# Last projection of a gated trunk: samples' columns in a group of their own, more products on GpSimd, sums in two pieces, v's weights requested earlier

## What was changed

At the end: the sample columns of the last projection get a group of their own ("p_ws", 64 matmuls of 16 columns into one bank) ahead of the third tile, and two VectorE operations on all 128 columns at once in place of a pair after every group; the third tile's groups are 256 columns wide. The sum over a tile's squares is taken in two pieces (four after its sixth group, four after the next tile's first two groups) in the side bank. The root of a tile comes after the third add of the next one, not the fifth. GpSimd multiplies all of the first two tiles and three of eight of the third; the last tile is stored in three transfers. At the start: the request for v's weights waits for the landing of the first shift tile, and the wait for the fourth tile goes to the request after it.

```diff
--- before.py
+++ after.py
@@ -100,7 +100,12 @@
 
 def on_gpsimd(ti, kc):
 
-    return ti == 0 or (ti == 1 and kc < KC // 2)
+    return ti < 2 or kc >= KC - 3
+
+
+def stores(h, ti):
+
+    return ((0, 2), (2, 5), (5, 8)) if (h, ti) == (1, len(TILES[1]) - 1) else ((0, 4), (4, 8))
 
 
 def share(i, n, items):
@@ -333,16 +338,21 @@
                         mark("xw", l, h, j, ti)
             return
         for ti in range(len(tiles)):
+            if ti == last:
+                group("p_ws", (), ("xs",), (use("m", l, h, T_WO), use("m", l, h, T_WO + 1)))
+                mark("xs")
             for j in range(KC):
                 f = use("m", l, h, T_WO + j // 4)
                 group("p_wo", (l, h, j, ti), ("xw", l, h, j, ti), (f,))
                 mark("xw", l, h, j, ti)
                 self.squares(self.nl, 1, ti, (j,))
-                if ti and j < 4:
-                    self.sum_of(self.nl, 1, ti - 1, (2 * j, 2 * j + 1), "bank")
-            if ti:
-                marks(("ms", "rstd"), self.nl, 1, ti - 1)
-        self.sum_of(self.nl, 1, last, range(KC), "bank")
+                if j == 5:
+                    self.sum_of(self.nl, 1, ti, range(4), "side")
+                if ti and j < 2:
+                    self.sum_of(self.nl, 1, ti - 1, (2 * j + 4, 2 * j + 5), "side")
+                if ti and j == 2:
+                    marks(("ms", "rstd"), self.nl, 1, ti - 1)
+        self.sum_of(self.nl, 1, last, range(4, KC), "side")
         marks(("ms", "rstd"), self.nl, 1, last)
         for ti in range(len(tiles)):
             for kc in range(KC):
@@ -689,8 +699,8 @@
                             ada(*places["M%d" % u])
 
 
-                def out_group(j, ti):
-                    c0, n, n_p = tiles[ti]
+                def out_group(j, ti, n):
+                    c0 = tiles[ti][0]
                     w = slot("m", l, h, T_WO + j // 4)
                     bk = bank("p_wo", l, h, j, ti)
                     for kc in range(KC):
@@ -705,16 +715,26 @@
                             if q == 0:
                                 e.wait_ge(*at("mg", l, h, KC - 1, ti, 2))
                             for j in range(4 * q, 4 * q + 4):
-                                out_group(j, ti)
+                                out_group(j, ti, tiles[ti][1])
                     continue
                 for ti in range(len(tiles)):
                     e.wait_ge(*at("mg", l, h, KC - 1, ti, 2))
+                    if ti == len(tiles) - 1:
+                        bk = bank("p_ws")
+                        for j in range(KC):
+                            w = slot("m", l, h, T_WO + j // 4)
+                            for kc in range(KC):
+                                b = j % 4 * 8 + kc
+                                ins = e.matmul(bk[:, j * NS:(j + 1) * NS], w[:, b * 128:(b + 1) * 128], self.mg[:, kc, HALF:HW], start=kc == 0, stop=kc == KC - 1)
+                        ins.then_inc(S["p_ws"], 1)
                     for j in range(KC):
                         e.wait_ge(*landed("m", l, h, T_WO + j // 4))
-                        out_group(j, ti)
-                        if ti and j < 4:
-                            mean_square(nl, 1, ti - 1, (2 * j, 2 * j + 1), "bank")
-                mean_square(nl, 1, len(tiles) - 1, range(KC), "bank")
+                        out_group(j, ti, tiles[ti][2])
+                        if j == 5:
+                            mean_square(nl, 1, ti, range(4), "side")
+                        if ti and j < 2:
+                            mean_square(nl, 1, ti - 1, (2 * j + 4, 2 * j + 5), "side")
+                mean_square(nl, 1, len(tiles) - 1, range(4, KC), "side")
 
 
 
@@ -733,6 +753,8 @@
             q = tile(ring, kind, l, h, ti, kc)
             if l:
                 e.wait_ge(*at("xw", l - 1, h, kc, ti))
+                if (l, h) == (nl, 1) and n > n_p:
+                    e.wait_ge(*at("xs"))
             else:
                 e.wait_ge(S["x_in%d" % (2 * h + ti)], 32 if (h, ti) == (1, 2) else 16)
             e.activation(out=q[:, 0:n], in_=self.xT[:, kc, h * HALF + c0:h * HALF + c0 + n], func=AF.Square).then_inc(S[kind], 1)
@@ -843,8 +865,7 @@
                             square(nl, 1, ti, kc)
                         for kc in range(KC):
                             if on_gpsimd(ti, kc):
-                                if kc == 0:
-                                    e.wait_ge(*at("sq", nl, 1, ti, KC - 1))
+                                e.wait_ge(*at("sq", nl, 1, ti, KC - 1))
                                 c0, n, n_p = tiles[ti]
                                 x = self.xT[:, kc, HALF + c0:HALF + c0 + n]
                                 e.activation(out=x, in_=x, func=AF.Identity, bias=0.0, scale=self.col(O_FG + kc)).then_inc(S["xg"], 1)
@@ -886,7 +907,7 @@
             c0, n, n_p = TILES[h][ti]
             x, y, t = self.msb[:, 0:n], self.rstd[:, c0:c0 + n], self.nwb[:, 0:n]
             if piece == 0:
-                e.wait_ge(*(at("p_ms", l, h, ti) if ring == "side" and (l, h) != (0, 0) else at("p_sq", l, h, ti, KC - 1)))
+                e.wait_ge(*(at("p_sq", l, h, ti, KC - 1) if (l, h) in ((0, 0), (nl, 1)) else at("p_ms", l, h, ti)))
                 e.tensor_scalar(out=x, in0=got(ring, "p_ms", l, h, ti)[:, 0:n], scalar1=1.0 / D, scalar2=EPS,
                                 op0=ALU.mult, op1=ALU.add).then_inc(S["ms"], 1)
                 e.wait_ge(*at("ms", l, h, ti))
@@ -1211,7 +1232,7 @@
                     bk = got("bank", "p_wo", l, h, j, ti)
                     x0 = h * HALF + c0
                     e.wait_ge(*at("p_wo", l, h, j, ti))
-                    if n > n_p:
+                    if n > n_p and (l, h) != (nl - 1, 1):
                         if j >= 2:
                             e.wait_ge(*at("xw", l, h, j - 2, ti))
                         step(e.tensor_tensor(out=self.smp[:, j % 2, :], in0=bk[:, n_p:n], in1=self.modT[:, l % 2, 16 + j, 1:N1], op=ALU.mult), "d_samp")
@@ -1232,19 +1253,24 @@
                     e.wait_ge(*at("xw", l, h, KC - 1, last))
                     continue
                 for ti in range(len(tiles)):
+                    if ti == last:
+                        xs = self.xT[:, :, SEQ:SEQ + NS]
+                        e.wait_ge(*at("p_ws"))
+                        step(e.tensor_tensor(out=self.hs[:, :, :], in0=got("bank", "p_ws")[:, 0:KC * NS].rearrange("p (a b) -> p a b", a=KC),
+                                             in1=self.modT[:, l % 2, 16:24, 1:N1], op=ALU.mult), "d_samp")
+                        e.tensor_tensor(out=xs, in0=xs, in1=self.hs[:, :, :], op=ALU.add).then_inc(S["xs"], 1)
                     for j in range(KC):
                         add_out(j, ti)
-                        if ti and j == 4:
+                        if ti and j == 2:
                             for piece in range(3):
-                                root(nl, 1, ti - 1, "bank", piece)
+                                root(nl, 1, ti - 1, "side", piece)
+                e.wait_ge(*at("xs"))
                 e.wait_ge(*at("xw", l, h, KC - 1, last))
+                for piece in range(3):
+                    root(nl, 1, last, "side", piece)
                 for kc in range(KC):
-                    if not on_gpsimd(last - 1, kc):
-                        final(1, last - 1, kc)
-                for piece in range(3):
-                    root(nl, 1, last, "bank", piece)
-                for kc in range(KC):
-                    final(1, last, kc)
+                    if not on_gpsimd(last, kc):
+                        final(1, last, kc)
 
 
 
@@ -1256,6 +1282,8 @@
             if k == ("a", 0, 0):
                 e.wait_ge(S["x_in1"], 16)
             if k == ("m", 0, 0, T_V):
+                e.wait_ge(*self.landed("a", 0, 0))
+            if k == ("m", 0, 0, T_A):
                 e.wait_ge(S["wq_in3"], 16)
             src = d["wa"][k[1], k[2], :, :] if k[0] == "a" else d["wm"][k[1], k[3], :, :]
             e.dma_start(out=self.slots[f % NSLOT][:, :], in_=src).then_inc(self.w_in[f % NSLOT], 16)
@@ -1270,8 +1298,7 @@
         for ti, (c0, n, n_p) in enumerate(TILES[1]):
             for kc in range(KC):
                 if on_gpsimd(ti, kc):
-                    if kc == 0:
-                        e.wait_ge(*self.at("rstd", self.nl, 1, ti))
+                    e.wait_ge(*self.at("rstd", self.nl, 1, ti))
                     x = self.xT[:, kc, HALF + c0:HALF + c0 + n]
                     e.wait_ge(*self.at("xg", ti, kc))
                     e.tensor_tensor(out=x, in0=x, in1=self.rstd[:, c0:c0 + n], op=ALU.mult).then_inc(S["fg"], 1)
@@ -1326,9 +1353,9 @@
         for h in range(2):
             for ti, (c0, n, n_p) in enumerate(TILES[h]):
                 x0 = h * HALF + c0
-                for q in range(2):
-                    e.wait_ge(*at("fg" if h and on_gpsimd(ti, 4 * q + 3) else "fy", h, ti, 4 * q + 3))
```

(4 more changed lines are left out.)

## The computation

```python
for l in range(4):                       # w_in: 1024 -> 12 parts; c: conditioning
    shift, scale, gate = split(silu(c) @ w_ada[l] + b_ada[l])
    h = rmsnorm(x, norm_g[l]) * (1 + scale) + shift
    a_b, a_c, a_h, a_g, b_u, b_v, b_g, c_x, c_g, m_a, m_b, m_c = split(h @ w_in[l])
    y_a, y_b, y_c = conv_branch(...), spatial_gate_branch(...), pool_branch(...)
    merged = sigmoid(m_a) * (y_a @ wb[0]) + sigmoid(m_b) * (y_b @ wb[1]) + sigmoid(m_c) * (y_c @ wb[2])
    x = x + gate * (merged @ w_out[l])
y = x * rsqrt(mean(x * x) + 1e-6) * final_g
```

## Baseline

| | before |
|---|---|
| median of 3 runs | 2386.66 us |
| profiled execution | 2387.11 us, span 2385.3 us |
| TensorE busy | 2315.5 us (97%) |
| VectorE busy | 1638.3 us (69%) |
| ScalarE busy | 844.0 us (35%) |
| GpSimd busy | 111.8 us (5%) |
| chain that ended last | PE 94%, DMA 3%, DVE 2%, issue 1% |
| TensorE's granted clock in 40 slices | 0.6 in the first, 0.8 in the last, 0.9 or more between |

### One profiled run, no edit

One profiled execution on the slowest core, in us unless ns is written; L12 is line 12 of the kernel. 1 busy time (PEld: TensorE's weight loads), 2 busy tenths in 40 slices (PEclk: granted clock), 3 DMA queues, 4 the chain that ended last, 5 costly groups with the idle time before them and its releaser, 6 DMA issues.

```text
span 2385.3 us, 43749 instructions; the slowest of 8 cores (2381.8 to 2385.5 us)
## 1 busy us (share of the span) xinstructions
PE 2315.5 (97%) x14172; PEld 1291.4 (54%) x14172; DVE 1638.3 (69%) x3303; ACT 844.0 (35%) x1576; POOL 111.8 (5%) x203
## 2 busy tenths in 40 slices
PE   2999999999999999999999999999999999999996
PEld 1444446666644445666654444566664444466664
DVE  4675676866767667776677667776676756767776
ACT  3343233433324324343233333343333432334333
POOL 0000000000000000000000000000000000000001
PEclk6999999999999999999999999999999999999998
DMA  9964465754454355565444546455444433445452
GB/s 224 177 112 73 85 124 94 105 94 81 84 101 86 71 88 95 93 104 91 79 85 85 93 81 113 74 91 99 87 85 78 76 73 74 91 83 69 90 113 81
DMA packets 54412, 225.56 MB, mean 95 GB/s; under 512 B 14960, under 2 KB 22000, under 8 KB 30896
## 3 DMA queue, kind: packets, MB, share of 16 engines
q0 software_dynamic: 26928, 192.43, 47.4%
q1 hardware_dynamic: 27264, 30.35, 4.3%
HBM read 405.14 MB, written 12.00 MB: 175 GB/s over the span
## 4 chain that ended last, share of the span: by engine, by line
PE 94%; DMA 3%; DVE 2%; issue 1%; SPq 0%; ACT 0%; DVEq 0%; ACTq 0%; POOLq 0%
PE bk L530 64%; PE bk L680 14%; PE bk L698 9%; PE bk L580 5%; DMA sb_xT<-wa 2%; PE side L544 1%; PE bk L629 1%; PE bk L643 1%; DMA sb_slot<-wm 0%; DMA sb_slot<-wa 0%; DVE sb_nwb L877 0%; DVE sb_nwb L876 0%; DVE sb_rstd L878 0%; DVE sb_xT L927 0%; DVE sb_xT L1219 0%
## 5 line engine op out<-in xcount | busy, mean ns | idle before, releaser
L530 PE MATMUL bk<-sb_hT,sb_slot 128*128 128x512 bf16 (+2 forms) x8960 | 1658.6, 338 | 1.3 <-DVE sb_tmp L882 0.7
L530 PEld LDWEIGHTS bk<-sb_hT,sb_slot 128*128 128x128 bf16 x8960 | 872.8, 98 | 687.6 <-issue 5.9
L833 ACT ACTIVATE sb_tmp<-bk 128x512 f32<-128x512 f32 (+2 forms) x480 | 247.0, 515 | 695.3 <-PE bk L530 631.9
L1168 DVE SCALAR_TENSOR_TENSOR sb_tmp<-sb_tmp,bk 128x512 f32<-128x512 f32 (+2 forms) x480 | 277.4, 583 | 298.8 <-PE bk L680 257.0
L698 PE MATMUL bk<-sb_mg,sb_slot 128*128 128x512 bf16 (+2 forms) x1280 | 226.1, 338 | 1.1 <-DVE sb_msb L890 1.1
L698 PEld LDWEIGHTS bk<-sb_mg,sb_slot 128*128 128x128 bf16 x1280 | 125.1, 98 | 99.8 <-issue 1.3
L1261 POOL DMA_DIRECT2D sb_slot<-wm x160 | 85.7, 536 | 1933.3 <-PE bk L530 1402.7
L787 ACT ACTIVATE sb_tmp<-sb_zbuf,sb_colsT 128x512 f32<-128x512 f32 (+2 forms) x80 | 58.2, 728 | 227.6 <-DVE sb_zbuf L1027 227.6
L680 PE MATMUL bk<-sb_yA,sb_slot 128*128 128x384 bf16 (+2 forms) x640 | 137.8, 338 | 0.0
L680 PE MATMUL bk<-sb_yC,sb_slot 128*128 128x384 bf16 (+2 forms) x640 | 137.8, 338 | 0.0
L680 PE MATMUL bk<-sb_yB,sb_slot 128*128 128x384 bf16 (+2 forms) x640 | 137.8, 338 | 0.0
(11 more groups left out here) (124 smaller groups left out, 1652.5 us busy)
## 6 DMA issues: line engine op xcount, KB each, us to landing
sb_slot<-wm POOLq DMA_DIRECT2D x160, 1024.0 KB, 10.1
sb_slot<-wa POOLq DMA_DIRECT2D x22, 1024.0 KB, 9.4
sb_xT<-xp SPq DMA_DIRECT2D x2, 2048.0 KB, 13.1
sb_xT<-wa SPq DMA_DIRECT2D x2, 2048.0 KB, 31.4
yp<-sb_xT SPq DMA_DIRECT2D x4, 1024.0 KB, 10.0
sb_xT<-xp SPq DMA_DIRECT2D x2, 1536.0 KB, 29.4
yp<-sb_xT SPq DMA_DIRECT2D x4, 768.0 KB, 3.5
sb_lnv<-lnv SPq DMA_DIRECT2D x8, 256.0 KB, 13.2
```

The source lines that it names most:

```text
L530: ins = e.matmul(bk, weights(kc), self.hT[:, kc, c0:c0 + wd], start=kc == 0, stop=kc == KC - 1)
L833: e.activation(out=gt[:, 0:n], in_=got("bank", "p_gt", *k)[:, 0:n], func=AF.Tanh, scale=0.5).then_inc(S["gt"], 1)
L1168: e.scalar_tensor_tensor(out=gt[:, 0:n], in0=gt[:, 0:n], scalar=1.0, in1=got("bank", "p_br", *k)[:, 0:n], op0=ALU.add, op1=ALU.mult).then_ ...
```

## Forecast, written ahead of the run

The prediction took TensorE to set the time except at the two ends, where the change acts. From 2386.7 us it took 2.7 off at the start and added 1.3 at the end: 2385.3 us, range 2381.5 to 2388.5 us.

## Timing with the edit

New time over old: 1.0037, so close to no change.

The change makes the kernel slower: 2396.10 us (median of 7 runs) against 2386.99 us, a ratio of 1.0037 with a 95% interval of 1.0024 to 1.0050, which is 9.1 us. The forecast was 2385.3 us.

What follows compares the result with a forecast made beforehand.

Steps and rivals of the forecast that it cites:

- the stops: Last projection, middle and last tiles: TensorE waits 3.5 to 4.5 us in each for the fourth column's square, behind VectorE's root.
- The start was to win 2.7 us: Start: v's weights, requested at the first shift tile, arrive earlier; at most 3.8 us can be won, 2.7 us taken.
- some 2 us of slack: Start: the fourth tile's cast can come some 2 us later, so sharing bandwidth with v's weights was given no price.
- the strongest way to the other side: Both ends: stops drop the clock fully, GpSimd slows VectorE's last root, weights delay the fourth tile, start wins nothing: 2390 us.
- the last root: End of the last projection: VectorE's last root starts about 2 us later than at 2373.1.
- the restarts: Last projection, after TensorE's two stops: clock 0.50, a 272-column matmul 0.38 us instead of 0.28; about 2 us each.
- the samples' 64 matmuls: Last projection: the sample columns' 64 short matmuls add 1.9 us on TensorE.
- The last products were to fall from 3.39 to 2.1 us: End: with three of the last tile's products off VectorE, the finals after the last root fall from 3.39 to 2.1 us.
- One more store: End: one more store must be issued after the final products; counted within the end's 1.3 us, no separate size given.
- +1.3 were forecast: End: later last root, shorter final products and one more store together bring the end about 1.3 us later.

## Review

### Why the prediction was wrong

The forecast was 1.4 us faster (2386.7 to 2385.3 us); the kernel became 9.1 us slower. The main cause is three new losses at the two ends of the kernel, each shown by a run that takes it away alone: two stops of TensorE in the last projection (4.8 us back when they are removed), the last tile's products on GpSimd (3.3 us back), and the early request of v's weights (2.2 us back). Without all three the kernel takes 2384.82 us, against 2396.10 us with them and 2387.23 us before the change. The forecast had the stops in its sum; it went wrong on the other two.

1. **The start was to win 2.7 us; it lost 2.4 us (v's first matmul at 58.39 us in the mean of the cores instead of 55.99).** The step that failed is that the transfer of v's weights "will share bandwidth with the fourth tile, whose cast has some 2 us of slack": the sharing had no price in the sum, and was taken to stay within the slack. While both ran, the DMA engines took 95 packets from GpSimd's queue and 94 from SyncE's in 6 us, but the weights' packets held them three times as long; the fourth tile kept a quarter of the engines, and its cast began 6.35 us later. The slack was larger than thought, by an estimate 3.9 us in the mean of the cores (55.99 us for v before the change, less 44.75 for the cast and the 7.3 that the kernel after needs between them), and still too small by 2.4 us. Everything behind the cast is a chain of 7.3 us up to v. With the request back in its old place the kernel took 2393.94 us and v began at 55.99 us. The forecast named this as part of the strongest way to the other side, but let it cost the gain only.

2. **TensorE stopped twice, as foreseen, and the last root came as much later as foreseen; the restarts were priced too high.** Foreseen were stops of 3.5 to 4.5 us, a restart at half clock for about 2 us each, 1.9 us for the samples' 64 matmuls, and the last root 2 us later than before. The stops were 3.29 and 4.40 us. The two groups behind the first took 3.77 us in the mean of the cores (2.76 to 5.33, for three cores kept the upper clock), and behind the second 3.44 us; with the root after the fourth add they took 2.76 and 1.91 us, so the restarts cost 1.0 and 1.5 us there. The samples' matmuls took 1.76 us. The last root came 2.03 us later, counted from the first add. Both stops come from one number: the root stood in VectorE's list ahead of the fourth add, and the sum of the first four squares stood in TensorE's list ahead of two groups. With the root one add later the kernel took 2391.29 us.

3. **The last products were to fall from 3.39 to 2.1 us; they took 3.65 us.** The step that failed is that three products on GpSimd are three less for VectorE, and the other five keep their price. VectorE's products took 0.99 us instead of 0.50 while GpSimd multiplied, and GpSimd's three took 0.95 us each for 272 columns, while 384 columns took 0.96 us beside VectorE's adds from PSUM. The profile of before had signs of it: the samples' additions of 16 columns in SBUF took 0.34 to 0.71 us each while GpSimd was at work, but for the first of them with 0.18 us, and an operation of the middle root with one operand in SBUF took 1.13 us beside the end of GpSimd's products, where the one after it, of the same form, took 0.36:

```profile
2361.53 1.13 DVE L872 TENSOR_SCALAR sb_nwb<-sb_msb 128x384 int32<-128x384 int32 x1
```

   The page "GPSIMD Engine Reference" of the Trainium skill, section "Specifications", lists GpSimd's SBUF interfaces as shared with VectorE, with contention for VectorE's instructions in a 2-port performance mode or with two SBUF inputs. By that rule, the trace agrees for two inputs, with VectorE at about half speed in the products and its adds from PSUM not slowed (0.48 us for 256 columns with and without GpSimd); whether the slowed operations with one input ran in such a mode, no run here shows.

4. **GpSimd's closing step was not in the sum at all.** It ended 7.69 us after GpSimd's last product, on every core of every kernel here. Before the change that was 6.7 us ahead of the end. On the slowest core after the change the last product ends at 2384.7 us and the step at 2392.4 us, where it ends the program 2.2 us later than the last store alone would have. With those products back on VectorE, and the three stores kept, the kernel took 2392.80 us and the wait at the closing barrier fell from 2.4 to 0.2 us.

5. **One more store was to cost part of a microsecond; it did, 0.54 us from the last product to the last request, but the end did not hang on it.** It cost that because VectorE's last product released two stores in a row; with three stores and all products on VectorE the last request follows the last product by 0.49 us, as with two.

In sum: at the start +2.2 us at the first add of the last projection, where -2.7 were forecast, and behind it +5.5 us, where +1.3 were forecast; of the 4.2 us missed there, 1.5 are VectorE's products, 2.2 the closing step, and the rest the last root beside GpSimd (5.09 us instead of 4.65). These shares are counted along VectorE and the stores. The end hangs on GpSimd, whose last product ends 7.92 us ahead of it on every core, so by these records faster products on VectorE alone would not have brought it forward; no run shows that by itself. The profiled executions account for 7.7 of the 9.1 us of the timed medians; the other 1.4 us stay open, and the profiled execution after the change was the shortest of its runs.

### What to carry to other kernels

Where transfers of two queues overlap, share the DMA engines out by packets, and weigh each packet by its time: here a transfer that wasn't urgent took three quarters of them from one that was. A stretch in which the two queues already overlap gives the price before the change is made. When work moves to GpSimd near the end of a program, add its closing step (7.7 us here) to its last operation, and price VectorE's operations with two SBUF operands at twice their time while it multiplies (here those of one integer operand were slowed up to three times). When one engine's list has a long piece in it, here a root of 5.5 us, look which of its results the next engine asks for first, and put the long piece behind that one.

### What the runs showed of the hardware

- Two queues at work together moved as many packets each (95 and 94 from 42 to 48 us after the change, 69 and 70 from 36 to 40 us before it), and the slower kind took its time from the other: 75.7 against 24.6% of the engines, and 81.9 against 20.1%.
- GpSimd's closing step ended 7.69 us after its last tensor operation, 7.685 to 7.688 us on every core of the six kernels here. The profile puts the wait for it down to TensorE.
- While GpSimd multiplied two SBUF tensors, VectorE's operations of the root on 272 columns took 1.04 us instead of 0.44 with two operands in SBUF and 0.90 instead of 0.30 with one (int32), its last products 0.99 instead of 0.50; its adds with an operand in PSUM were not slowed.
- After the same stop of 3.29 us TensorE's granted clock fell to 0.50 on five of eight cores, where two groups of eight 384-column matmuls took 3.94 to 5.33 us instead of 2.76, and stayed at 1.00 on three; after one of 4.40 us it fell on all eight.
